# A decoder layer on eight cores: a new program with other operand forms, 1 MB weight pieces in the FFN, and two load queues at the head

## What was changed

The program is written anew on the same tiling of tokens and of FFN groups. What it does otherwise:

- Gate/up weights come as two pieces of 1 MB a group, down weights as one; ring of raw weights 18 x 512 KB instead of 15. The high and the low part of a 1 MB piece are each one instruction of 2,048 columns.
- All low parts are VectorE's; GpSimd makes none. GpSimd builds the bias from a table with two selects, and broadcasts the gain rows over the partitions.
- Keys and values, scores, attention over the values and the last down group are single float32 matmuls on unsplit operands.
- The input comes untransposed; TensorE transposes it. VectorE takes its mean squares. The pool mixer's input of the block before is taken of its last 32 tokens only.
- The down product of a group lags by two groups instead of one.
- SyncE's queue begins with the input; ScalarE's queue issues a table of constants and the four key/value pieces.

```diff
-RAW, RING = 15, 8
+RAW, RING = 18, 8
+PIECES = [("kv", i, 1, 512) for i in range(4)]
+PIECES += [("q", i, 1, 1024) for i in range(4)]
+PIECES += [("u", i, 1, 1024) for i in range(4)]
+PIECES += [("out", i, 1, 1024) for i in range(8)]
+LAG = 2
 for _g in range(GROUPS):
-    PIECES += [("gate_up", 4 * _g + i, COLS) for i in range(4)]
-    if _g:
-        PIECES += [("down", FF_TILES * (_g - 1) + c, COLS) for c in range(FF_TILES)]
+    PIECES += [("gate_up", 2 * _g + i, 2, 1024) for i in range(2)]
+    if _g >= LAG:
+        PIECES += [("down", _g - LAG, 2, 1024)]
+PIECES += [("down", GROUPS - 2, 2, 1024)]
+PIECES += [("last", h, 1, 1024) for h in range(2)]
...
         @block.sync
-            for i in range(4):
-                sp.dma_start(x_raw[...], xt[i]).then_inc(x_in[i], 16)
-                if i == 0:
-                    sp.dma_start(sm[:, :], small).then_inc(small_in, 16)
-                load_piece(i)
-            for i in range(3):
-                load_piece(PIECE[("q", i)])
-            sp.dma_start(cst[:, :], consts).then_inc(const_in, 16)
...
-            sp.wait_ge(sums_full, 1)
-            sp.dma_start(bias, bias_rows).then_inc(bias_in, 16)
+            for h in range(2):
+                sp.dma_start(x_own[:, HALF * h:HALF * h + HALF], x2[OWN][:, HALF * h:HALF * h + HALF]).then_inc(x_in[h], 16)
+            sp.dma_start(x_halo[:, :], x2[HALO]).then_inc(halo_in, 16)
+            load_piece(PIECE[("q", 0)])
+            load_piece(PIECE[("q", 1)])
+            sp.dma_start(near_bias, bias_table).then_inc(bias_in, 16)
...
+            for n in range(PIECE[("out", 0)], len(PIECES)):
                 load_piece(n)
+                if n == PIECE[("out", 4)]:
+                    sp.wait_ge(g_mix_ready, 1)
+                    sp.dma_start(row_last, ...).then_inc(g_last_in, 16)
...
         @block.gpsimd
-            for n in LO_BY_POOL:
-                low(n)
+            nc.gpsimd.affine_select(bias[:, :, CUR, :], near_bias, ...)
+            nc.gpsimd.affine_select(bias[:, :, PREV, :], near_bias, ...).then_inc(table_ready, 1)
+            nc.gpsimd.tensor_scalar(bias[:, :, PREV, :], bias[:, :, PREV, :], before, None, ALU.add)
+            nc.gpsimd.partition_broadcast(scale_b[...], row_scale).then_inc(scale_ready, 1)
+            nc.gpsimd.tensor_tensor(wp[:, :, :], wp[:, :, :], scale_b[:, :, :], ALU.mult)
+            nc.gpsimd.partition_broadcast(g_mix[:, :], row_mix).then_inc(g_mix_ready, 1)
+            nc.gpsimd.partition_broadcast(g_last, row_last).then_inc(g_last_ready, 1)
...
         @block.scalar
+            act.dma_start(fst[:, :], first).then_inc(first_in, 16)
+            for i in range(4):
+                n = PIECE[("kv", i)]
+                act.dma_start(whole(n), source(n)...).then_inc(raw_in[raw_slot(n)], 16)
...
+            for at, n in enumerate(FFN_PIECES):          # ScalarE; VectorE's loop is the same with hidden, low
+                what, i, _, _ = PIECES[n]
+                if what == "gate_up" and i % 2 == 1:
+                    silu_of(i // 2)
+                if what == "gate_up" and i % 2 == 0 and i > 0:
+                    hidden_hi(i // 2 - 1)
+                if at + AHEAD < len(FFN_PIECES):         # AHEAD = 4
+                    high(FFN_PIECES[at + AHEAD])
...
         @block.vector
+                nc.vector.tensor_tensor(half(n, LO), whole(n), half(n, HI).bitcast(F32), ALU.subtract).then_inc(lo_done, 1)
+                nc.vector.tensor_tensor_reduce(out=scrap, in0=x, in1=x, scale=1.0 / D, scalar=eps_col, op0=ALU.mult,
+                                               op1=ALU.add, accum_out=x_mean[:, b:b + 1]).then_inc(meant, 1)
...
         @block.tensor
+            def keys_and_values(b):
+                for k in range(KD):
+                    last = nc.tensor.matmul(ps[:, BANK_KV[b], 0:4 * HEAD_DIM], x_t[:, b, k, :],
+                                            whole_weights(n, 256 * (k % 2), 256), start=k == 0, stop=k == KD - 1)
...
+            for g in range(GROUPS):
+                gate_up(g, 0)
+                if g >= 1:
+                    transpose_hidden(g - 1)
+                gate_up(g, 1)
+                if g >= LAG:
+                    down(g - LAG)
+            transpose_hidden(GROUPS - 1)
+            down(GROUPS - 2)
+            pe.wait_ge(hid_whole_ready, 1)
+            for h in range(2):
+                for c in range(FF_TILES):
+                    last = nc.tensor.matmul(ps[:, BANK_DOWN[h], :], hid_whole[:, P * c:P * c + P],
+                                            whole_weights(n, HALF * c, HALF), start=False, stop=c == FF_TILES - 1)
```

More of the change, by code:

```diff
@@ L74 @@
[L74 to L97, removed]
+IDENT, G_PRE_MIX, G_PRE_FFN, SINKS, BEFORE = 0, P, P + KD, P + 2 * KD, P + 2 * KD + HEADS
@@ new lines @@
+PIECES += [("last", h, 1, 1024) for h in range(2)]
+PIECE = {(what, i): n for n, (what, i, _, _) in enumerate(PIECES)}
+FFN_PIECES = [n for n, (what, _, _, _) in enumerate(PIECES) if what in ("gate_up", "down")]
+WHOLE = ("kv", "last")
+RAW, RING = 18, 8
+RAW_AT, SPLIT_AT, SPLIT_RANK = [], [], []
+_raw = _split = _rank = 0
+for _what, _, _n, _ in PIECES:
+    RAW_AT.append(_raw)
+    SPLIT_AT.append(_split)
+    SPLIT_RANK.append(_rank)
+    _raw += _n
+    if _what not in WHOLE:
+        _split += _n
+        _rank += 1
@@ new lines, with raw_slot, raw_turn @@
+WARM_UP = 24
+HOLD_CLOCK = 14
+AHEAD = 4
+BANK_XT = (0, 1)
+BANK_XTH = (2, 3)
+BANK_KV = (4, 5)
+BANK_Q = 6
+BANK_KT, BANK_RS, BANK_QT = 1, 3, 2
+BANK_U = (7, 0)
+BANK_SCORES = ((3, 4), (5, 6))
+BANK_PROBS = ((3, 4), (5, 6))
+BANK_HEADS = (7, 0)
+BANK_POOLED, BANK_MIXED = 1, 2
+BANK_OUT = (1, 2)
+BANK_X1 = (3, 4, 5, 6)
+BANK_GATE_UP = (7, 0)
+BANK_HID = (3, 4)
+BANK_DOWN = (5, 6)
+def raw_slot(n):
+    return RAW_AT[n] % RAW
+def raw_turn(n):
+    return sum(raw_slot(m) == raw_slot(n) for m in range(n + 1))
@@ L98, in hybrid_layer, with held_before @@
+def held_before(at, pieces_at, ring, n):
+    mine = range(pieces_at[n], pieces_at[n] + PIECES[n][2])
+    return [m for m in range(n) if at(m) and any(
+        pieces_at[m] <= s - ring < pieces_at[m] + PIECES[m][2] for s in mine)]
+def hybrid_layer(nc, x2, first, bands, bias_table, rows, w_kv, w_q, w_u, w_pool, w_out, w_gate_up, w_down, w_last, out):
     with ExitStack() as ctx:
@@ L199, in source, with whole, half, weights @@
         def source(n):
-            what, i, _ = PIECES[n]
-            return {"kv": w_kv, "u": w_u, "q": w_q, "out": w_out, "gate_up": w_gate_up, "down": w_down}[what][i]
-        def part(n, p, k=None, width=None):
-            lo, hi = (0, PIECES[n][2]) if k is None else (width * k, width * k + width)
-            return split[:, n % RING, p, lo:hi]
-        def await_lo(eng, n):
-            eng.wait_ge(lo_by_pool if n in LO_BY_POOL else lo_by_dve, lo_rank(n))
-        def await_used(eng, n):
-            eng.wait_ge(pieces_used, n + 1)
-        def low_piece(eng, subtract, n, done):
-            eng.wait_ge(hi_by_act, n + 1)
-            subtract(part(n, LO), raw[:, n % RAW, 0:PIECES[n][2]], part(n, HI).bitcast(F32),
-                     ALU.subtract).then_inc(done, 1)
-        def per_head(bank, b):
-            return ps[:, bank, P * b:P * b + P].rearrange("p (v d) -> p v d", v=KV_HEADS)
+            what, i, _, _ = PIECES[n]
+            return {"kv": w_kv, "u": w_u, "q": w_q, "out": w_out, "gate_up": w_gate_up, "down": w_down,
+                    "last": w_last}[what][i]
+        def whole(n):
+            _, _, halves, cols = PIECES[n]
+            return raw[:, raw_slot(n):raw_slot(n) + halves, 0:cols]
+        def half(n, part):
+            at = SPLIT_AT[n] % RING
+            return split[:, part, at:at + PIECES[n][2], :]
+        def weights(n, col, width):
+            at = SPLIT_AT[n] % RING + col // 1024
+            return [split[:, part, at, col % 1024:col % 1024 + width] for part in (HI, LO)]
+        def whole_weights(n, col, width):
+            return raw[:, raw_slot(n), col:col + width]
+        def await_landed(eng, n):
+            eng.wait_ge(raw_in[raw_slot(n)], 16 * raw_turn(n))
+        def await_used(eng, n):
+            eng.wait_ge(used, SPLIT_RANK[n] + 1)
         block = ctx.enter_context(nc.Block())
@@ L239, in _ @@
+            load_piece(PIECE[("q", 2)])
             load_piece(PIECE[("q", 3)])
-            for i in range(3):
+            load_piece(PIECE[("u", 0)])
+            sp.dma_start(row_scale, rows[:, 0:POOL_WIDTH]).then_inc(scale_in, 16)
+            sp.dma_start(wp[:, :, :], w_pool).then_inc(wp_in, 16)
+            for i in range(1, 4):
                 load_piece(PIECE[("u", i)])
-            sp.wait_ge(sums_full, 1)
-            sp.dma_start(bias, bias_rows).then_inc(bias_in, 16)
-            load_piece(PIECE[("u", 3)])
@@ L246, in _ @@
[L246 to L252 removed]
+            sp.dma_start(bnd[:, :], bands).then_inc(bands_in, 16)
+            sp.dma_start(row_mix, rows[:, POOL_WIDTH:POOL_WIDTH + D]).then_inc(g_mix_in, 16)
@@ L280, in high @@
             def high(n):
```

(174 more changed lines are left out.)

722 lines of the change are left out of this document (298 added, 424 removed).

## The program it belongs to

```python
h = rmsnorm(x, g_pre_mix)
u, q, k, v = split(h @ w_in)                 # 512, 8x64, 2x64, 2x64 columns
pool = (trailing_mean(u, windows 2,4,8,16) - u) @ w_pool * pool_scale     # four groups of 128 columns
logits = q @ k.T / 8 + rel_bias[bucket]      # window of 128 keys: own block and the block before
attn = softmax_with_sink(logits, sinks) @ v
x = x + rmsnorm(concat(pool, attn) @ w_out, g_post_mix)
h = rmsnorm(x, g_pre_ffn)
f = (silu(h @ w_gate) * (h @ w_up)) @ w_down # 1024 -> 2816 -> 1024
x = x + rmsnorm(f, g_post_ffn)
```

## Baseline

| what | us |
|---|---|
| time, median of 3 runs (lowest to highest) | 181.92 (180.98 to 183.11) |
| time of the profiled execution: span of the slowest core, core 6 | 180.6 |
| spans of the eight cores | 177.1 to 180.6 |
| busy: TensorE, VectorE, ScalarE, GpSimd | 159.3, 142.5, 119.6, 47.0 |
| bytes moved by DMA, mean rate | 49.34 MB, 273 GB/s |

### One profiled run, no edit

One profiled execution on the slowest core, in us unless ns is written; L12 is line 12 of the kernel. 1 busy time (PEld: TensorE's weight loads), 2 busy tenths in 40 slices (PEclk: granted clock), 3 DMA queues, 4 the chain that ended last, 5 costly groups with the idle time before them and its releaser, 6 DMA issues.

```text
span 180.6 us, 2193 instructions; the slowest of 8 cores (177.1 to 180.6 us)
## 1 busy us (share of the span) xinstructions
PE 159.3 (88%) x762; PEld 131.4 (73%) x762; DVE 142.5 (79%) x177; ACT 119.6 (66%) x184; POOL 47.0 (26%) x22
## 2 busy tenths in 40 slices
PE   6678793979779999599999969999999999999970
PEld 6676791668559988568878858888888888888750
DVE  0476007274999899998899999999999999997724
ACT  3478045325767996499698929595967769596560
POOL 2000000040050699024505230514234150505000
PEclk9999755799999999969999999999999999999996
DMA  6899939999999999984998999999999999993003
GB/s 118 192 309 302 334 124 290 254 290 285 373 336 318 339 388 284 259 306 131 311 288 260 365 280 337 350 329 338 338 329 325 302 322 329 314 344 123 0 0 116
DMA packets 14411, 49.34 MB, mean 273 GB/s; under 512 B 1728, under 2 KB 1728, under 8 KB 14272
## 3 DMA queue, kind: packets, MB, share of 16 engines
q1 hardware_dynamic: 14400, 49.20, 86.0%
HBM read 48.67 MB, written 0.52 MB: 272 GB/s over the span
## 4 chain that ended last, share of the span: by engine, by line
PE 41%; DVE 24%; DMA 17%; ACT 8%; issue 5%; SPq 3%; DVEq 0%; ACTq 0%
DVE split L215 16%; PE ps L638 11%; PE ps L639 10%; PE ps L640 10%; DMA raw<-w_down 10%; DMA cst<-consts 6%; ACT split L284 6%; PE ps L682 3%; SPq L229 2%; DVE x_raw L490 2%; DVE stat L500 1%; PE ps L740 1%; PE ps L816 1%; SPq L232 1%; PE ps L795 1%
## 5 line engine op out<-in xcount | busy, mean ns | idle before, releaser
L215 DVE TENSOR_TENSOR split<-raw,split 128x1024 fp32r<-128x1024 f32 (+1 forms) x70 | 106.6, 1561 | 9.0 <-ACT split L284 7.5
L284 ACT CAST split<-raw 128x1024 fp32r<-128x1024 f32 (+1 forms) x86 | 84.0, 1028 | 3.3 <-DMA raw<-w_kv 2.1
L215 POOL TENSOR_TENSOR split<-raw,split 128x1024 fp32r<-128x1024 f32 x16 | 43.9, 2746 | 84.3 <-ACT split L284 84.3
L638 PE MATMUL ps<-split,attn 128*128 128x512 f32 x88 | 36.1, 410 | 0.0
L639 PE MATMUL ps<-split,attn 128*128 128x512 f32 x88 | 35.0, 397 | 0.0
L640 PE MATMUL ps<-split,attn 128*128 128x512 f32 x88 | 34.9, 397 | 0.0
L638 PE MATMUL ps<-split,xg 128*128 128x512 f32 (+1 forms) x40 | 15.9, 398 | 8.8 <-DVE split L215 8.8
L640 PEld LDWEIGHTS ps<-split,attn 128*128 128x128 f32 x88 | 16.9, 193 | 3.8
L638 PEld LDWEIGHTS ps<-split,attn 128*128 128x128 f32 x88 | 16.9, 192 | 3.5 <-issue 0.2
L639 PEld LDWEIGHTS ps<-split,attn 128*128 128x128 f32 x88 | 17.0, 193 | 3.3
L415 ACT CAST q_parts<-ps 128x256 fp32r<-128x256 f32 x11 | 4.1, 373 | 20.8 <-PE ps L816 20.8
(11 more groups left out here) (102 smaller groups left out, 185.5 us busy)
## 6 DMA issues: line engine op xcount, KB each, us to landing
raw<-w_gate_up SPq DMA_DIRECT2D x44, 512.0 KB, 11.6
raw<-w_down SPq DMA_DIRECT2D x22, 512.0 KB, 11.1
raw<-w_out SPq DMA_DIRECT2D x8, 512.0 KB, 14.3
raw<-w_q SPq DMA_DIRECT2D x4, 512.0 KB, 10.0
raw<-w_u SPq DMA_DIRECT2D x4, 512.0 KB, 14.6
x_raw<-xt SPq DMA_DIRECT2D x4, 256.0 KB, 6.3
raw<-w_kv SPq DMA_DIRECT2D x4, 256.0 KB, 6.8
squares<-bias_rows SPq DMA_DIRECT2D x1, 1024.0 KB, 6.5
```

The source lines that it names most:

```text
L215: subtract(part(n, LO), raw[:, n % RAW, 0:PIECES[n][2]], part(n, HI).bitcast(F32), ALU.subtract).then_inc(done, 1)
L284: nc.scalar.copy(part(n, HI), raw[:, n % RAW, 0:PIECES[n][2]]).then_inc(hi_by_act, 1)
L638: nc.tensor.matmul(to, x[HI], w[HI], start=start, stop=False)
```

## Forecast, written ahead of the run

A chain of waits was taken to bound the kernel up to 78 us, then TensorE the FFN. Gains of 7, 3 and 2 us less 1 and 1 made 10, all before the FFN: 172 us, range 165 to 179.

## Measured

The kernel now needs 6.5% more time.

The changed kernel takes 1.0647 times as long as the kernel before (95% interval 1.0554 to 1.074). It took 193.58 and 193.79 us, beside 180.98 to 184.6 us in the five executions of before.

What follows compares the result with a forecast made beforehand.

Steps and rivals of the forecast that it cites:

- The step that failed: Ahead of the FFN: GpSimd's bias and broadcasts delay something by 1 us.
- The head: Start of the kernel: constants' wait and mean squares leave the chain, keys and values unsplit, loads not waiting; 7 us gained.
- the sum of all gains ahead of the FFN: Before the first FFN product: all gains and losses together give 10 us, so the FFN starts at about 68 us.
- The terms of 7, 2 and 1 us: Ahead of the FFN: 7 head, 2 less pool input and shorter score path; GpSimd's delay and VectorE's extra pieces cost 1 each.
- The undisturbed low parts: Output weights: three low parts take 3.7 us instead of 6.6 without GpSimd's share, 3 us gained; VectorE's extra pieces take back 1.
- The FFN: From its first product: TensorE-bound stretch left whole at 97 us, the end behind it at 5.5; no gain there.
- the other side that the prediction named: FFN: VectorE becomes the bound at 9.4 us a group, front unchanged, giving 193 us; chance of slower 0.07.

## Looking back

### Why the prediction was wrong

The prediction was 172 us, 165 to 179, with 0.88 for faster. The kernel became slower: 193.6 and 193.8 us against 181.0 to 184.6.

**The step that failed.** Of the new work on GpSimd the prediction said that its bias and broadcasts "delay something by 1" us. They delay the FFN by about 12. In the changed kernel GpSimd stands for 5.9 to 6.7 us at each change between ordinary instructions and broadcasts over the partitions, while no loads run; in variants of it with loads running beside the whole pause, it stands for 9.9 to 14.7 us. The bias, the scale broadcast, the multiplication and the gain broadcast alternate between the two kinds, and a further 11.4 us pass ahead of the first select (an instruction that masks the bias), so their chain ends at 58 us; added up without the pauses it would end at about 28 (an estimate from these times). The row that the scale broadcast reads lay in the queries' tile, so ScalarE could not copy the queries out of PSUM before it: their product was done at 35.3 us and they left at 43.1. With the same instructions and the same waits, but the broadcasts ahead of the selects and the loads of their two rows moved up with them, the queries left at 32.8 us, the FFN's input came 11.8 us earlier and the kernel took 181.2 to 182.9 us: these pauses, and what waits for them, are the main cause of the outcome, 10.7 to 12.6 us. With the broadcasts replaced by loads of replicated rows it took 181.2. The Trainium skill, GPSIMD Engine Reference, section 2.1 (Instruction dispatch), says of a GpSimd routine (a kernel, in its words) that the first call when it is freshly loaded "additionally pays an IRAM-load of approximately 6 µs", with no instruction of its own in the profile. The pauses without loads beside them, 5.9, 6.7 and 5.9 us, are near that figure; those beside loads of 338 to 350 GB/s, 9.9, 11.7 and 12.6 us, are well above it. That a routine is loaded anew at every change is an inference: no view of these profiles shows what GpSimd does in a pause.

**The second wait.** The stop of SyncE's queue, 38.5 us for the gain broadcast, was not in the prediction at all. It hung on the same pauses and stood behind the queries' wait. With the scale row moved out of the queries' tile and nothing else changed, the kernel took 189.7 us and ScalarE waited for output weights. With only SyncE's wait taken away it took 197.5 us: the loads now ran beside the pause ahead of the scale broadcast, which was 11.7 us instead of 5.9.

**The head.** "I put 7 us on this", for the constants, the mean squares, the unsplit keys and values and the loads that no longer wait: the sum of all gains ahead of the FFN was to be 10 us, with its first product at 68 instead of 78.2 us. With the broadcasts first it came at 77.2 us on the slowest core, 1.1 us earlier than before. The prediction read what leaves the chain and not what takes its place. Issued from ScalarE's queue beside the query pieces and the bias table of SyncE's, the last key/value piece landed at 16.3 us, and both blocks were done at about 24, where the kernel before has its first query product at 16.4. With these pieces issued from SyncE's queue behind the input (landing at 10.3 us) the first FFN product moved to 73.2 us and the time to 178.3. So the new head is worth 5.0 us on the slowest cores, half of the sum, and that only with both repairs; by the median of the eight cores it is 8.0. Of the missing part 1.9 us is the spread of the eight transposes ahead of the FFN (3.3 us instead of 1.4), where VectorE does low parts between the pieces of the residual; no run takes that away. The terms of 7, 2 and 1 us were not measured one by one.

**The undisturbed low parts.** Here the prediction took 3 us off three low parts of output weights, since GpSimd's subtractions no longer run beside them, and this was right in mechanism and size: with the broadcasts first, the five such low parts behind 62 us take 5.75 us together, 1.15 each; the three on the chain of the kernel before took 6.58.

**The FFN.** Right in the main: 102.5 us were predicted from its first product to the end, and 103.4 were measured (102.4 before). TensorE is busy 20.0 of 20.0 us from 110 us on, and VectorE with all the low parts 18.2 of 20.0, so the other side that the prediction named (VectorE as the bound at 9.4 us a group, 193 us) did not come about. That its 193 us is what was measured is chance. Of the 1.0 us more, some 0.7 are the last group's eight float32 matmuls, 3.5 us instead of twelve times 0.23. By the median of the eight cores the stretch is 1.9 us longer (103.4 against 101.5), and what the rest of that is was not told apart.

### What to carry to other kernels

On an engine that stands still between two kinds of instructions (here GpSimd, 6 us and more each time) the number of changes is a cost of its own: group the broadcasts, put them first while nothing waits, or let the loads replicate the rows. Before placing a row in a tile that another engine overwrites, ask who then waits for whom: a helper engine off the chain came onto it through an alias. And when a step leaves the chain, read the landing of the next load behind it before counting its whole length as a gain; a second queue gave its loads no precedence over those of the first (16.3 us for pieces that landed at 10.3 from the first queue).

### What the runs showed of the hardware that was not expected

- GpSimd's pause before a broadcast or behind one is longer with loads beside it: 5.9 and 6.7 us with none, 9.9 to 12.6 us at 338 to 350 GB/s. The kernel in which SyncE's queue no longer waits shows both within one execution (11.7, then 6.9 and 5.7).
- With the broadcasts first, the selects behind them had no such pause: GpSimd was idle for 3.6 to 5.8 us until their table landed, and the shortest of these times is below every pause seen here; the pause came at the addition. With the selects first, 11.4 us without a named cause passed ahead of the first select, beside loads of 329 GB/s, and there was no pause at the addition. With no broadcasts in the program there was none at all. Why the first select had to wait with the broadcasts behind it, and not otherwise, is open.
- In the changed kernel TensorE's granted clock fell to 0.5 (1.2 GHz) in the stretch from 40 to 50 us, behind the idle time from 35.3 to 43.8 us, and the first products of the pool input behind it took 0.43 us each instead of 0.23. This is part of what the wait of the queries costs, and no run parts it from the wait itself.
- A VectorE low part of 1,024 columns takes 2.0 us beside GpSimd's addition to the bias and 1.14 us with GpSimd idle (kernel with the broadcasts first, at 30.9 and 28.6 us).
